# Split sums of the hidden state moved from VectorE and ScalarE to GpSimd, and a product of the ConvFFN cut in two

**Profiler page.** How to read it: one execution, slowest core, us unless ns; L and a number is a source line. 1 busy time by engine, 2 the same in 40 slices (tenths; PEclk the granted TensorE clock), 3 DMA queues, 4 the chain that set the end, 5 groups by cost and what they waited for, 6 DMA issues and landing times. The chain is left out here.

```text
span 1478.6 us, 21899 instructions
## 1 busy us (share of the span) xinstructions
PE 1358.1 (92%) x8208; PEld 674.7 (46%) x8208; DVE 957.9 (65%) x1793; ACT 539.3 (36%) x862; POOL 425.6 (29%) x425
## 2 busy tenths in 40 slices
PE   2699999979899889899998899999999999999986
PEld 1455555545555444345443344444444444444432
DVE  8566766738567647586745687158871588616766
ACT  3312212227566631043223554035530365304522
POOL 6301110134344302323423333013340144201336
PEclk9999999989999988999999899999999999999998
DMA  7111111027677759550003221012310122101202
GB/s 236 43 29 44 35 38 34 11 80 129 125 158 154 145 108 268 171 179 11 8 1 105 72 77 52 1 45 84 86 43 0 58 72 86 43 0 58 72 15 107
DMA packets 183735, 114.05 MB, mean 77 GB/s; under 512 B 83551, under 2 KB 168495, under 8 KB 183367
## 3 DMA queue, kind: packets, MB, share of 16 engines
q1 hardware_dynamic: 183631, 112.65, 28.5%
HBM read 83.77 MB, written 10.15 MB: 64 GB/s over the span
## 5 line engine op out<-in xcount | busy, mean ns | idle before, releaser
L1848 PE MATMUL PS<-all_MT,all_WS 128*128 128x512 f16 x1056 | 241.7, 382 | 12.0 <-ACT ffn_UC L2067 11.6
L1906 PE MATMUL PS<-ffn_WD,ffn_HG 128*128 128x512 f16 x1032 | 225.0, 380 | 1.8 <-DVE all_HRES L2268 1.8
L1848 PE MATMUL PS<-all_HT,all_WS 128*128 128x512 f16 x792 | 181.9, 379 | 6.0 <-PEq L1415 2.8
L477 PE MATMUL PS<-all_WS,all_HT 128*128 128x512 f16 x768 | 172.5, 382 | 4.8 <-SPq L431 4.8
L1848 PEld LDWEIGHTS PS<-all_MT,all_WS 128*128 128x128 f16 x1056 | 103.0, 100 | 136.2 <-ACT ffn_UC L2067 16.5
L1906 PEld LDWEIGHTS PS<-ffn_WD,ffn_HG 128*128 128x128 f16 x1032 | 101.1, 98 | 125.6 <-issue 2.9
L838 PE MATMUL PS<-all_WS,all_HT 128*128 128x384 f16 x768 | 131.6, 329 | 2.8 <-SPq L731 2.8
L2169 DVE SCALAR_TENSOR_TENSOR ffn_C<-ffn_UC,all_CWS,ffn_C 128x511 f32<-128x511 f32 (+1 forms) x132 | 109.4, 829 | 29.7 <-ACT ffn_C L2036 25.3
L1848 PEld LDWEIGHTS PS<-all_HT,all_WS 128*128 128x128 f16 x792 | 75.4, 98 | 99.1 <-ACT ffn_UC L2071 7.1
L2125 POOL TENSOR_TENSOR ffn_HG<-ffn_C,ffn_HG 128x1032 f16<-128x1032 f32 x22 | 62.2, 2829 | 201.7 <-ACT ffn_HG L2010 201.7
L477 PEld LDWEIGHTS PS<-all_WS,all_HT 128*128 128x128 f16 x768 | 75.5, 99 | 90.3 <-SPq L431 5.2
(11 more groups left out here) (268 smaller groups left out, 2223.3 us busy)
## 6 DMA issues: line engine op xcount, KB each, us to landing
all_WS<-in_w_down SPq DMA_DIRECT2D x22, 512.0 KB, 3.3
ffn_F<-in_w_up SPq DMA_DIRECT2D x21, 512.0 KB, 4.0
ffn_F<-in_w_up SPq DMA_DIRECT2D x42, 256.0 KB, 4.6
all_STG<-in_w_in SPq DMA_DIRECT2D x32, 256.0 KB, 3.3
all_STG<-in_w_in SPq DMA_DIRECT2D x32, 192.0 KB, 3.0
samples_KC<-in_cache_k_win SPq DMA_DIRECT2D x24, 256.0 KB, 4.2
all_HRES<-in_x_prompt SPq DMA_DIRECT2D x8, 512.0 KB, 7.8
out<-attention_QKV SPq DMA_DIRECT2D x64, 64.0 KB, 1.6
```

The costliest lines, as they stand in the source:

```text
L477: mm = nc.tensor.matmul(Z(p, s)[:n], HT[:, a, k, s * P:s * P + n], WS[:, slot, b, k, :], start=(k == 0 and (a, b) == (0, 0)), stop=(k == K ...
L1848: mm = nc.tensor.matmul(out, UW[:, u, a, s, k], rhs(b, k), start=(start and k == ks[0] and (a, b) == (0, 0)), stop=(stop and k == ks[-1] a ...
L1906: mm = nc.tensor.matmul(db[:, half], HG[:, a, l, t * P:(t + 1) * P], WD[:, b, l, half * 512:(half + 1) * 512], start=(l == 0 and (a, b) == ...
```

**Old kernel.**

- median of 3 runs (lowest to highest): 1486.48 us (1480.41 to 1489.84)
- the profiled execution's own time; its span: 1480.41 us; 1478.6 us
- PE, DVE, ACT, POOL busy: 92%, 65%, 36%, 29%
- last PE work of the mixer stage ends; first of ffn begins: 777.19 us; 780.01 us
- PE idle before L1848 that `snap_b` (L2067) ended, whole span: 11.6 us, of it 8.3 us at 818.6 us
- weight loads of L1848 held up by `snap_d` (L2071): 7.1 us in 22 times
- PE idle before L1454 (`turn`), 640 to 900 us: 2.1 us (POOL L1616), 1.6 us (ACT L1569)
- POOL L1614 (the power), 700 to 850 us: 878 ns each

**Reference program.**

```python
h1 = layer_norm(ALPHA * h + mix, ln1_g, ln1_b)                 # 1024 prompt rows, 8 sample rows, 1024 columns
u = h1 @ w_up                                                   # 1024 -> 5632
up = jnp.concatenate([prefix, u], axis=1)
c = conv_b + sum(conv_w[j] * up[:, j:j + T] for j in range(3))
a, g = jnp.split(c, 2, axis=-1)
f = (a * jax.nn.gelu(g)) @ w_down
e = jax.nn.sigmoid(h1 @ w_ple_gate) * (p @ w_ple_proj)
h = layer_norm(ALPHA * h1 + f + e, ln2_g, ln2_b)
```

**Change tried.** In the mixer stage the saved tile is no longer copied from PSUM by ScalarE, and the differences are no longer taken from PSUM by VectorE: GpSimd adds the high and low parts of the tile again from SBUF (`whole`) and makes all four sums itself, with a scratch tile RS. The wait of its `diff(t)` for `t_lo` and the places of `t_high` and `t_low` in their engines' orders are new. In the ffn stage the product A12 (12 matmuls) is cut into 6 before and 6 after S1, the wait for the second half of the split weights is taken at the head of a chunk, and chunk 0 splits the sums of chunk 1 earlier.

```diff
 # TensorE, turn(t)
-                            pe.wait_ge(saved, BASE + min(t, HALF))
-                        if t > HALF:
-                            pe.wait_ge(t_diff, BASE + t - HALF)
 # ScalarE: save(t) is gone; in its loop over t
-                        if HALF <= t + 1 < NT:
-                            t_high(t + 1)
+                        if HALF < t:
+                            t_high(t - 1)
 # GpSimd
+                    def whole(dst, t):
+                        pool.wait_ge(lo_ready, BASE + t + 1)
+                        return nc.gpsimd.tensor_tensor(dst.rearrange("p (k n) -> p k n", n=P), HT[:, 0, :, t * P:(t + 1) * P],
+                                                       HT[:, 1, :, t * P:(t + 1) * P], ALU.add)
+
+                    def save(t):
+                        pool.wait_ge(wlo, BASE + SAVE_AFTER[t])
+                        whole(SAVE[t], t).then_inc(saved, 1)
+
                     def diff(t):
-                        pool.wait_ge(t_diff, BASE + t - HALF + 1)
-                        nc.gpsimd.tensor_tensor(TF[:, 2], TF[:, 1], SAVE[t - HALF][:, 0:512], ALU.subtract)
-                        nc.gpsimd.tensor_tensor(TF[:, 3], SAVE[t - HALF][:, 512:D], TF[:, 1], ALU.subtract).then_inc(t_ready, 1)
+                        u = t - HALF
+                        if u:
+                            pool.wait_ge(t_lo, BASE + u)
+                        else:
+                            pool.wait_ge(up_taken, BASE + 1)
+                        whole(RS, t).then_inc(t_half, 1)
+                        pool.wait_ge(saved, BASE + HALF)
+                        pool.wait_ge(t_half, BASE + 2 * u + 1)
+                        nc.gpsimd.tensor_tensor(TF[:, 2], RS[:, 512:D], RS[:, 0:512], ALU.subtract).then_inc(t_half, 1)
+                        nc.gpsimd.tensor_tensor(TF[:, 0], RS[:, 0:512], SAVE[u][:, 0:512], ALU.subtract)
+                        pool.wait_ge(t_half, BASE + 2 * u + 2)
+                        nc.gpsimd.tensor_tensor(TF[:, 1], TF[:, 2], SAVE[u][:, 0:512], ALU.add).then_inc(t_diff, 1)
+                        pool.wait_ge(t_diff, BASE + u + 1)
+                        nc.gpsimd.tensor_tensor(TF[:, 3], SAVE[u][:, 512:D], TF[:, 1], ALU.subtract).then_inc(t_ready, 1)
...
+                    pool.wait_ge(ln_in, BASE + 32)
+                    deviation(0)
+                    for t in range(NT + 1):
+                        n, u = rows(t), t % 2
+                        if t < NT:
+                            deviation(t + 1)
                         pool.wait_ge(gained, BASE + t + 1)
                         nc.gpsimd.tensor_tensor(HRES[:n, t], HRES[:n, t], LNP[:n, 1], ALU.add).then_inc(h1_ready, 1)
...
+                        if 0 < t <= HALF:
+                            save(t - 1)
                         if t > HALF:
                             diff(t - 1)
 # VectorE: its diff(t) is gone; in its loop over t
-                        if HALF <= t < NT:
-                            t_low(t)
                         if t < NT:
                             low(t + 1)
-                        if HALF <= t + 1 < NT:
-                            diff(t + 1)
...
                         add(t)
+                        if HALF < t:
+                            t_low(t - 1)
 # ffn, TensorE, up(c)
-                            pe.wait_ge(uw_lo, 2 * c - 1)
+                            pe.wait_ge(uw_lo, 2 * c)
...
-                        part_product(W(c), u, A12, lambda b, k: HT[:, b, 4 + k, 0:HS]).then_inc(p2, 1)
+                        part_product(W(c), u, A12, lambda b, k: HT[:, b, 4 + k, 0:HS], ks=range(0, 2), stop=False)
                         pe.wait_ge(snap_b, c + 1)
                         part_product(X(c), u, S1, lambda b, k: TH[:, b, T1, k], start=False, more=True).then_inc(p5, 1)
+                        part_product(W(c), u, A12, lambda b, k: HT[:, b, 4 + k, 0:HS], ks=range(2, 4), start=False).then_inc(p2, 1)
 # ffn, ScalarE: up_high(1, True) now stands ahead of snap_b of chunk 0; VectorE: up_low(1, True) ahead of its use of snap_d
```

More of the change, by code:

```diff
@@ L1389, in build @@
              e_ready, row_ready, up_in, up_hi, parts_done, pp_ready, hts_ready, up_chain, up_sums, saved, t_half, t_diff,
-             t_ready, t_hi, t_lo, d_half, d_ready, d_hi) = sems(
+             t_ready, t_hi, t_lo, d_half, d_ready, d_hi, up_taken) = sems(
                 "ln_in whi wlo mixed r_ready stats aggr var_ready rstd_ready xn_ready gained "
@@ L1393, in build @@
                     "e_ready row_ready up_in up_hi parts_done pp_ready hts_ready up_chain up_sums saved t_half t_diff "
-                    "t_ready t_hi t_lo d_half d_ready d_hi")
+                    "t_ready t_hi t_lo d_half d_ready d_hi up_taken")
             w_in_s = sems(" ".join(f"w_in_s{c}" for c in range(SLOTS)))
@@ L1403, in build @@
             TF = SPARE[:, 1]
+            RS = SPARE[:, 0, 0:2].rearrange("p s n -> p (s n)")
             SAVE = (STG[:, 4], STG[:, 5], STG[:, 2], STG[:, 3])
@@ L1564, in copy_parts @@
                         nc.scalar.activation(PP[:], src.rearrange("p b n -> p (b n)"), ACT.Copy).then_inc(pp_ready, 1)
[L1566 to L1569, removed]
                     def t_high(t):
@@ L1578, in _ @@
                     high(0)
-                    save(0)
                     high_p(0)
@@ L1585, in _ @@
                             high(t + 1)
-                        if t + 1 < HALF:
-                            save(t + 1)
                         if t == 1:
@@ L1604, in _, with deviation @@
                     count_from_base(pool, 2)
-                    def diff(t):
-                        pool.wait_ge(t_diff, BASE + t - HALF + 1)
-                        nc.gpsimd.tensor_tensor(TF[:, 2], TF[:, 1], SAVE[t - HALF][:, 0:512], ALU.subtract)
-                        nc.gpsimd.tensor_tensor(TF[:, 3], SAVE[t - HALF][:, 512:D], TF[:, 1], ALU.subtract).then_inc(t_ready, 1)
-                    pool.wait_ge(ln_in, BASE + 32)
-                    for t in range(NT + 1):
+                    def whole(dst, t):
[5 more added lines that the diff above has]
+                        whole(SAVE[t], t).then_inc(saved, 1)
+                    def diff(t):
+                        u = t - HALF
[12 more added lines that the diff above has]
+                        nc.gpsimd.tensor_tensor(TF[:, 3], SAVE[u][:, 512:D], TF[:, 1], ALU.subtract).then_inc(t_ready, 1)
+                    def deviation(t):
                         n, u = rows(t), t % 2
@@ L1667, in low @@
                                                        S_ACT, HT[:, 0, :, t * P:t * P + n], ALU.mult, ALU.subtract).then_inc(lo_ready, 1)
[L1669 to L1676, removed]
                     def t_low(t):
@@ L1733, in _ @@
                             dve.wait_ge(up_hi, BASE + 2)
-                            nc.vector.scalar_tensor_tensor(UW[:, 0, 1, 3:7], US, S_W, UW[:, 0, 0, 3:7], ALU.mult, ALU.subtract)
+                            nc.vector.scalar_tensor_tensor(UW[:, 0, 1, 3:7], US, S_W, UW[:, 0, 0, 3:7], ALU.mult,
+                                                           ALU.subtract).then_inc(up_taken, 1)
                         if t == NT - 1:
@@ L1874, in up @@
                         part_product(X(c), u, A11, lambda b, k: HT[:, b, k, 0:HS]).then_inc(p1, 1)
-                        if c:
-                            pe.wait_ge(uw_lo, 2 * c)
                         if c >= 2:
@@ L2059, in step @@
                             up_high(c + 1, False)
-                        if c and c + 1 < NCH:
                             up_high(c + 1, True)
@@ L2073, in step @@
                         nc.scalar.activation(ZP[:], PS[:, 6, 0:2 * P], ACT.Copy).then_inc(zp_ready, 1)
-                        if c == 0:
-                            up_high(1, True)
                         tap_a(c, 0)
@@ L2223, in step @@
                             gate_product(c - 1)
-                        if c and c + 1 < NCH:
+                        if c + 1 < NCH:
                             up_low(c + 1, True)
@@ L2229, in step @@
                         nc.vector.tensor_tensor(UC3[:, 0], UC3[:, 0], W(c), ALU.add).then_inc(c11_done, 1)
-                        if c == 0:
-                            up_low(1, True)
                         taps_a(c)
```

**Effect.** Run time went up by 3.4%.

With the change the kernel takes 1536.86 us (1531.14 to 1540.23, 4 runs) against 1486.5 us before: a ratio of 1.0339, 95% interval [1.0293, 1.0386]. It is slower by 50 us.

What follows compares the result with a forecast made beforehand. TensorE, busy 92% of the span, was taken to bound both stages; 14.5 + 15.5 + 10.5 + 6 - 4 gave about +43 us on 1486.5 us, so 1529 us, range 1508 to 1546.

Steps and rivals of the forecast that it cites:

- a ring through TensorE's last product: Mixer stage: GpSimd's diff(5) waits for t_low(4), that for embed(5), and h1(7) stands behind diff(5); chain some 16.4 us.
- turn(7) was to come about 14.5 us later: Mixer stage: the chain from the end of embed(5) at about 739.1 us moves turn(7) from 741.04 by about 14.5 us.
- turn(8) was to lose some 15.5 us: Mixer stage: the same ring holds turn(8) behind diff(6), some 15.5 us.
- The end of the stage was to come 10.5 us later: Mixer stage's end: diff(7) waits for t_low(6), so the stage ends at about 790 instead of 779.7 us: 10.5 us.
- Three restarts at the lower clock: TensorE after idling: 12 matmuls had taken about 2.5 us more than elsewhere; three such restarts cost some 6 us.
- The mixer's old waits: Mixer stage: TensorE's waits of the kernel before were entered as a gain, -3 us.
- The ffn stage was taken as -1 us net: Ffn stage: more and less waiting from the cut A12 and chunk 0's earlier splits, taken together as -1 us.
- The two opposite effects: Ffn stage: half of A12 covers snap_b less, so more waiting, and snap_d more, 7.1 us held up at most.
- The way to the other side: Both stages: if GpSimd's diffs overlapped TensorE's products, some 1476 us; faster by over 1% got 0.03, within 1% 0.07.
- The 8 us counted for chunk 1 of the ffn stage: Ffn stage, in the way to the other side: 8 us won at chunk 1, beside 7 us of snap_d.

**Why the prediction was right, and what it missed.**

The main cause of the loss: in the changed kernel the split of each difference was placed behind work that needs TensorE's products of the same iteration, the high part on ScalarE behind the sigmoid of the gate product, and the low part (t_low) on VectorE behind the add that needs the last product; GpSimd's next diff waited for the low part, and the shift that TensorE's next transpose needs stood behind that diff. With the two splits moved ahead of this work, and all the rest of the change in place, the kernel went from 1536.9 to 1496.2 us. Neither split was moved alone. The other cause: the power of tile 2 stood ahead of the shift of tile 1; putting it back alone took the kernel to 1525.2 us. With both moved it took 1482.9 us against 1486.6 before.

- **The change was forecast to make a ring through TensorE's last product, with 1529 us (1508 to 1546).** The time was 1536.9 us, inside the range and 8 us above the middle. The ring was there, in the order named: add, t_low, diff, power, shift, transpose. The nearness of the sum is in part luck: from turn(6) to the ffn stage the ring, the end of the stage and the lower clock cost 41.2 us in the trace where 46.5 had been entered, while in the early tiles the kernel lost 9.4 us where 3 were to be won.
- **turn(7) was to come about 14.5 us later.** From turn(6) to turn(7) the kernel took 29.16 us against 16.22: 12.9 us more. Most of the difference of 1.6 us is one of durations: the two adds took 2.5 us together, where 3.0 had been put in; GpSimd's five sums 7.3 us (2.12 us for 1024 columns, 1.26 us each for 512) for 7.6, the power 0.54 us for 0.9, and the shift 2.33 us for 2.5. The Trainium skill, GPSIMD Engine Reference, section 3.1, gives 4497 ns for a float32 add of 2048 columns, which would be an estimated 2.2 us for 1024; the trace agrees, with 2.33 us for the float32 shift and 2.12 us for the sum of two f16 parts.
- **turn(8) was to lose some 15.5 us.** It lost 15.64 us, 14.45 of it in the wait and the rest at the lower clock.
- **The end of the stage was to come 10.5 us later.** The wait at the head of the ffn stage grew from 2.8 to 13.1 us, by 10.3. The terms named for it (2.3, 7.6, 1.9 and 2.3 us behind an add that ended at 775.3) add up to 789.4 us, which is 9.7 us past 779.7 and not 10.5.
- **Three restarts at the lower clock were to cost 6 us.** At the 2.5 us each that had been read they are 7.5 us. Counted against the kernel before, TensorE's work behind turn(7) and turn(8) took 1.2 and 2.3 us more, and the first 12 matmuls of the ffn stage 4.42 us against 2.75: 5.2 us. The first is small because the kernel before lost 1.6 us to the clock at the same place. The Trainium skill, TensorE: Matmul & The Clock Gate, Part 1, has the same two levels, 1.2 GHz after idling and 2.4 GHz when busy; the trace agrees, with a granted clock of 1.00 where TensorE worked through, 0.50 for some 5 us behind the wait of turn(7), and 0.72 to 0.82 on average over stretches with a stop.
- **The mixer's old waits were to be won back, -3 us.** This step failed. The copy of the saved tile on ScalarE, which held turn(1) for 1.55 us before, did go, but the new order of power and shift on GpSimd was read in the diff and priced only in the late tiles, where the power has long been possible. For tile 2 it wasn't: VectorE took its statistics only after the last weight splits, and they were ready at 661.8 us. turn(1) waited 8.6 us, and with the lower clock behind it the stage stood 9.8 us further back at turn(2), 7.06 + 2.69. Put back alone it gave 11.6 us. This one term is larger than the 8 us by which the time lay above the forecast. With the power put back and the splits moved ahead as well, the mixer from turn(0) to the head of the ffn stage took 127.9 us against 130.5 in the kernel before: the old waits were then won back, 2.5 us of the 3, of which 1.6 are the clock behind turn(7).
- **The ffn stage was taken as -1 us net.** With its part alone the kernel took 1486.1 us, ratio 0.9992 [0.9968, 1.0016]: no difference that the runs could resolve. The two opposite effects that were named are both seen. `snap_d` no longer holds TensorE up (7.1 us in 22 times before, not among the releasers of L1856's weight loads after), and in the changed kernel `snap_b` held the matmuls up in 11 chunks, before in 7, for nearly the same sum, 11.9 and 11.6 us.
- **The way to the other side**, some 1476 us if the differences overlapped the products, did not come, because they didn't overlap. With the splits moved ahead and the power put back they do, and the kernel took 1482.9 us: the condition was the right one. Its price was not: the terms named for it, 10.5 us for the end of the stage less 7 and 8, give some 1482 us and not 1476, and that the time came so near to 1482 is luck. The end of the stage cost 0.2 us (23.28 against 23.10), and the ffn part alone gave 0.5 us by the medians, which is within their noise. The 8 us counted for chunk 1 of the ffn stage were not won: S1 of chunk 1 waited 8.26 us before, and with the ffn part alone S1 of chunk 0 waited 8.26 us, 17.5 us behind the head of the stage.

Some us of the traces' difference lie outside the two stages. The profiled execution of the changed kernel reached turn(0) 3.5 us later than that of the kernel before, in stages that the change doesn't touch; one wait of TensorE there, at L1344 for VectorE's L1247, was 3.8 us long against 0.2. In the three other kernels with the new mixer stage turn(0) came 6.2 to 9.2 us later and that wait was 1.7 to 2.2 us; in the kernel with the old mixer stage they were 0.9 and 0.6 us. These are single executions, and the profiled one of the kernel before took 1480.4 us where its median was 1486.6. Whether the delay belongs to the new mixer stage stays open; the two orders don't hang on it, as all kernels with an order put right have the new mixer stage too.

**What to carry to other kernels.**

When work moves to an engine with time to spare, its amount can be the lesser question: here 25.6 us more of GpSimd's busy time cost nothing once the orders were right. Write down for each wait that is new where its producer stands in its own engine's order, and what stands behind the waiter in the waiter's order. Where the two paths meet in the bottleneck engine, every iteration pays the whole chain, as turn(7) and turn(8) did with 15 us each. Taking an instruction one iteration ahead is safe only if its input is early in every iteration, so check the first ones apart, where other work (here the weight splits) still holds the producer. And a wait that an experiment removes should be looked for in the neighbouring step: 8.26 us in chunk 1 became 8.26 us in chunk 0.

**What the runs showed of the hardware.**

Short waits and the clock. Three rows give the stretch from turn(7) to turn(8), first in the kernel before, then in the changed kernel with only the splits moved ahead, then in the changed kernel with the splits moved ahead and the power of tile 2 put back behind the shift; the granted clock is the third number from the end.

```profile
741.04:756.91 15.87, 15.87 (x70) 7.58 (x70) 8.09 (x8) 4.12 (x4) 7.61 (x6) 0.89 0.00 1
757.77:773.65 15.88, 15.88 (x70) 7.33 (x70) 8.58 (x6) 3.72 (x4) 10.65 (x6) 0.89 0.00 0
746.14:760.39 14.25, 14.24 (x71) 6.96 (x71) 8.58 (x6) 3.78 (x4) 10.65 (x6) 1.00 0.00 0
```

turn(7) began after waits of 1.96, 2.40 and 2.39 us. The last two kernels run the same code from turn(2) on and waited alike, and yet the clock fell in one and stayed in the other. So the length of the last wait alone didn't decide whether the clock fell; 1.6 us hung on it, and what did decide it is open.

Small instructions of VectorE can take as long as one of GpSimd that runs beside them. The timeline of the same kernel (splits ahead, power put back), start and duration first:

```profile
765.21 2.13 POOL L1597 TENSOR_TENSOR all_WS<-all_HT 128x1024 f32<-128x1024 f16 x1 [4.88 <-DVE all_MT L1691]
765.30 2.09 DVE L1749 COPY all_HTS<-all_HT 128x128 f16<-128x128 f16 x1
...
767.48 1.27 POOL L1613 TENSOR_TENSOR all_WS<-all_WS 128x512 f32<-128x512 f32 x1
767.52 1.26 DVE L1754 CAST all_HTD<-mixer_DT 128x32 f16<-128x32 f32 x1
```

The same copy took 0.20 us and the same cast 0.18 us in the kernel before, where GpSimd was idle at that point. Each ended with GpSimd's instruction. The Trainium skill, SBUF — State Buffer, section "SBUF: two separate sides", says that the port pair that the two engines share is an exclusive lock: for certain kinds of VectorE's instructions, whichever engine starts first has it for the whole instruction and the other waits. The trace agrees in the times; that this copy and this cast are of those kinds no run here shows. Here it cost nothing, as TensorE waited for neither.
